# Keeping bf16 copies of weights and inputs in memory for later tiles

## What was changed

Ten pieces of w_in, and the four tiles of x, are written to memory as bf16 by SyncE's queue when they have been loaded for the first time; each later use reads that copy with SyncE's queue, without a cast. First uses, and the two pieces of the memory keys and values (`km`, `vm`), are still loaded by GpSimd's queue with a cast; a slot of the ring is refilled only after its copy has been written. The output weights are cast from memory to memory by GpSimd's queue, in four parts at the events `halo` of the tiles 1 (two parts), 2 and 3, and SyncE loads the result in one transfer at the place in the plan where the four casts stood.

```diff
+    wb_d = nc.dram_tensor("wb_s", [10, P, 8, 512], BF16, kind="Internal").ap()
+    xb_d = nc.dram_tensor("xb_s", [4, P, 8, 512], BF16, kind="Internal").ap()
+    wob_d = nc.dram_tensor("wob_s", [P, 16, 1024], BF16, kind="Internal").ap()
...
+        KEPT = [("xm", 0), ("xm", 1), ("zm", 0), ("zm", 1), ("k", 0), ("v", 0), ("q", 0), ("qc", 0), ("za", 0), ("zc", 0)]
+        def first_use(g):
+            return not any(WL[k][0:2] == WL[g][0:2] for k in range(g))
...
             @block.gpsimd
...
                         w.wait_ge(*bank.is_full((k0, 1 if k0 == "vm" else 4 * p0 + 3, j0)))
+                        if first_use(g - 3) and k0 not in ("km", "vm"):
+                            w.wait_ge(*d_ws[g % 3][g - 3])
...
-                    if kind == "ldw":
+                    if kind == "ldw" and first_use(a[0]):
                         load_weights(*a)
-                    elif kind == "ldx":
+                    elif kind == "ldx" and a[0] < 4:
                         load_x(*a)
+                    elif kind == "halo":
+                        load(d_wos, (a[0],), wob_d[:, 4 * a[0]:4 * a[0] + 4, :], w_out_v[:, 4 * a[0]:4 * a[0] + 4, :])
+                        if a[0] == 1:
+                            load(d_wos, (0,), wob_d[:, 0:4, :], w_out_v[:, 0:4, :])
...
-                    elif kind == "ldwo":
-                        w.wait_ge(*d_cats[3])
-                        w.wait_ge(*hn[3, 3, 3])
-                        w.wait_ge(*bank.is_free(("tr", 3, 3)))
-                        for q4 in range(4):
-                            load(d_wo, (q4,), WO[:, 4 * q4:4 * q4 + 4, :], w_out_v[:, 4 * q4:4 * q4 + 4, :])
             @block.sync
...
+                def keep_weights(g):
+                    w.wait_ge(*(d_w0[3]["w"] if g == 0 else d_w[g % 3][g]))
...
+                    sp.dma_start(out=wb_d[KEPT.index(WL[g][0:2])], in_=WR[g % 3][:]).then_inc(*d_ws[g % 3].inc(g))
+                def load_weights(g):
+                    k0, p0, j0 = WL[g - 3]
+                    w.wait_ge(*bank.is_full((k0, 1 if k0 == "vm" else 4 * p0 + 3, j0)))
...
+                    sp.dma_start(out=WR[g % 3][:], in_=wb_d[KEPT.index(WL[g][0:2])]).then_inc(*d_wb[g % 3].inc(g))
+                def keep_x(n):
+                    w.wait_ge(*d_x[n % 2][n])
+                    sp.dma_start(out=xb_d[n], in_=X[n % 2][:]).then_inc(*d_xs[n % 2].inc(n))
...
+                    if kind == "pj" and a[1] % 4 == 0 and a[3] == 3:
+                        g = wslot(*a[0:3])[0]
+                        if first_use(g) and a[0] not in ("km", "vm"):
+                            keep_weights(g)
+                        if a[0] == "xm" and a[1] == 0:
+                            keep_x(a[2])
+                    elif kind == "ldw" and not first_use(a[0]):
+                        load_weights(*a)
+                    elif kind == "ldx" and a[0] >= 4:
+                        load_x(*a)
+                    elif kind == "ldwo":
+                        w.wait_ge(*d_cats[3])
+                        w.wait_ge(*hn[3, 3, 3])
+                        w.wait_ge(*bank.is_free(("tr", 3, 3)))
+                        w.wait_ge(*d_wos[3])
+                        sp.dma_start(out=WO, in_=wob_d).then_inc(*d_wo.inc("w"))
```

More of the change, by code:

```diff
@@ L452, in build_nc @@
         d_w = [sig("d_w%d" % k, 16) for k in range(3)]
+        d_wb = [sig("d_wb%d" % k, 16) for k in range(3)]
+        d_ws = [sig("d_ws%d" % k, 16) for k in range(3)]
+        d_xs = [sig("d_xs%d" % k, 16) for k in range(2)]
+        d_wos = sig("d_wos", 16)
+        d_xb = [sig("d_xb%d" % k, 16) for k in range(2)]
         d_w0 = [sig("d_w0%d" % c, 16) for c in range(4)]
@@ L559, in project @@
                             w.wait_ge(*d_w0[c]["w"])
+                        elif first_use(g):
+                            w.wait_ge(*d_w[sl][g])
                         else:
-                            w.wait_ge(*d_w[sl][g])
+                            w.wait_ge(*d_wb[sl][g])
                         if kind in ("km", "vm"):
@@ L565, in project @@
                             n, xs = xslot(kind, j)
-                            w.wait_ge(*d_x[xs][n])
+                            w.wait_ge(*(d_x if n < 4 else d_xb)[xs][n])
                         acquire(b, key)
@@ L777, in output @@
                         acquire(b, ("O", i, half))
-                        w.wait_ge(*d_wo[3])
+                        w.wait_ge(*d_wo["w"])
                         w.wait_ge(*d_catl[T // 3][T])
@@ L1346, in load_x @@
                     if n >= 2:
-                        w.wait_ge(*bank.is_full(("zm", 7, n - 2) if n < 6 else ("zc", 3, n - 6)))
-                    load(d_x[n % 2], (n,), X[n % 2][:], xT_v[:, :, 512 * (n % 4):512 * (n % 4) + 512])
+                        w.wait_ge(*bank.is_full(("zm", 7, n - 2)))
+                        w.wait_ge(*d_xs[n % 2][n - 2])
+                    load(d_x[n % 2], (n,), X[n % 2][:], xT_v[:, :, 512 * n:512 * n + 512])
                 def load_pos(j):
@@ L1447, in load_row, with load_x @@
                     sp.dma_start(out=XROW[row_slot(i)], in_=x_d[sl128[i], :]).then_inc(*d_xr[row_slot(i)].inc(i))
+                def keep_weights(g):
+                    w.wait_ge(*(d_w0[3]["w"] if g == 0 else d_w[g % 3][g]))
+                    if g == 0:
+                        for c in range(3):
+                            w.wait_ge(*d_w0[c]["w"])
+                    sp.dma_start(out=wb_d[KEPT.index(WL[g][0:2])], in_=WR[g % 3][:]).then_inc(*d_ws[g % 3].inc(g))
+                def load_weights(g):
+                    k0, p0, j0 = WL[g - 3]
+                    w.wait_ge(*bank.is_full((k0, 1 if k0 == "vm" else 4 * p0 + 3, j0)))
+                    g0 = [k[0:2] for k in WL].index(WL[g][0:2])
+                    w.wait_ge(*d_ws[g0 % 3][g0])
+                    if first_use(g - 3) and k0 not in ("km", "vm"):
+                        w.wait_ge(*d_ws[g % 3][g - 3])
+                    sp.dma_start(out=WR[g % 3][:], in_=wb_d[KEPT.index(WL[g][0:2])]).then_inc(*d_wb[g % 3].inc(g))
+                def keep_x(n):
+                    w.wait_ge(*d_x[n % 2][n])
+                    sp.dma_start(out=xb_d[n], in_=X[n % 2][:]).then_inc(*d_xs[n % 2].inc(n))
+                def load_x(n):
+                    w.wait_ge(*bank.is_full(("zm", 7, n - 2) if n < 6 else ("zc", 3, n - 6)))
+                    w.wait_ge(*d_xs[n % 2][n - 4])
+                    if n < 6:
+                        w.wait_ge(*d_xs[n % 2][n - 2])
+                    sp.dma_start(out=X[n % 2][:], in_=xb_d[n - 4]).then_inc(*d_xb[n % 2].inc(n))
                 def spill_trig(j):
@@ L1488, in _ @@
                     kind, a = ev[0], ev[1:]
-                    if kind == "tra":
+                    if kind == "pj" and a[1] % 4 == 0 and a[3] == 3:
[14 more added lines that the diff above has]
+                        sp.dma_start(out=WO, in_=wob_d).then_inc(*d_wo.inc("w"))
+                    elif kind == "tra":
                         spill_trig(*a)
```

## The computation

```python
proj = x @ w_in
x_m, z_m, q_a, k_a, v_a, z_a, q_c, z_c = _split_cols(proj, IN_SPLITS)

x_conv = jax.nn.silu(_causal_conv(x_m, mlstm_conv_w, mlstm_conv_b))
q_m = _blockdiag(x_conv, mlstm_wq)
k_m = _blockdiag(x_conv, mlstm_wk)
v_m = _blockdiag(x_m, mlstm_wv)
gates = jnp.concatenate([q_m, k_m, v_m], axis=-1) @ mlstm_w_gates + mlstm_b_gates
...
h = _mlstm_chunkwise(heads(q_m), heads(k_m) * (MLSTM_HEAD_DIM ** -0.5), heads(v_m),
                     i_pre, jax.nn.log_sigmoid(f_pre))
...
out_m = (h + mlstm_skip * x_conv) * jax.nn.silu(z_m)
qa = _rotary(q_a.reshape(bsz, s, MOBA_HEADS, MOBA_HEAD_DIM), positions)
ka = _rotary(k_a.reshape(bsz, s, MOBA_HEADS, MOBA_HEAD_DIM), positions)
out_a = _moba_attention(qa, ka, va).reshape(bsz, s, MOBA_WIDTH) * jax.nn.silu(z_a)
out_c = _memory_attention(qc, mem, w_mem_kv).reshape(bsz, s, MEM_WIDTH) * jax.nn.silu(z_c)

mixed = jnp.concatenate([out_m, out_a, out_c], axis=-1) @ w_out
x = _layer_norm(DEEPNORM_ALPHA * x + mixed, ln_g, ln_b).astype(x.dtype)
```

## The kernel as it stood

| | |
|---|---|
| median of 3 runs | 822.25 us (821.12 to 854.91) |
| the profiled execution | 822.44 us, span of its slowest core 820.9 us |
| spans of the cores | 802.6 to 820.9 us |
| TensorE matmul busy | 696.4 us, 85% |
| VectorE, ScalarE, GpSimd busy | 494.2, 411.6, 180.7 us |
| read from memory, written | 134.35 MB, 14.68 MB |

### Its profile

One profiled execution on the slowest core, in us unless ns is written; L12 is line 12 of the kernel. 1 busy time (PEld: TensorE's weight loads), 2 busy tenths in 40 slices (PEclk: granted clock), 3 DMA queues, 4 the chain that ended last, 5 costly groups with the idle time before them and its releaser, 6 DMA issues.

```text
span 820.9 us, 13773 instructions; the slowest of 8 cores (802.6 to 820.9 us)
## 1 busy us (share of the span) xinstructions
PE 696.4 (85%) x3966; PEld 341.2 (42%) x4040; DVE 494.2 (60%) x980; ACT 411.6 (50%) x772; POOL 180.7 (22%) x219
## 2 busy tenths in 40 slices
PE   1699799999989997879657479989899998999785
PEld 0265455555545654544223134434333343333232
DVE  3307556895798587562552067771767742877656
ACT  0334456675766666525846064545545457555300
POOL 8003222353337235522450030001300000000000
PEclk9879899999999999989999599999899999999989
DMA  9993996099449929899879964139321130100131
GB/s 104 184 188 58 139 142 119 13 156 193 92 76 138 172 55 150 152 161 150 133 222 184 175 112 103 53 120 191 61 66 53 52 153 2 46 31 28 52 128 77
DMA packets 68008, 91.99 MB, mean 112 GB/s; under 512 B 6880, under 2 KB 58208, under 8 KB 66912
## 3 DMA queue, kind: packets, MB, share of 16 engines
q0 software_dynamic: 59296, 58.99, 49.6%
q1 hardware_dynamic: 8640, 32.12, 10.9%
HBM read 134.35 MB, written 14.68 MB: 182 GB/s over the span
## 4 chain that ended last, share of the span: by engine, by line
PE 56%; DVE 14%; DMA 12%; issue 8%; ACT 6%; POOL 3%; DVEq 1%; ACTq 0%; POOLq 0%; another core or an unknown queue 0%; SPq 0%
PE ps L577 20%; PE ps L783 11%; DMA arena<-w_in 9%; PE ps L588 3%; DMA arena<-pos 3%; PE ps L741 3%; PE ps L701 3%; PE ps L699 2%; DVE arena L1207 2%; PE ps L571 2%; DVE arena L1064 2%; PE ps L753 1%; DVE arena L1063 1%; POOL arena L1368 1%; POOL arena L1329 1%
## 5 line engine op out<-in xcount | busy, mean ns | idle before, releaser
L577 PE MATMUL ps<-arena 128*128 128x512 bf16 x1104 | 305.8, 395 | 51.0 <-DMA arena<-w_in 28.3
L577 PEld LDWEIGHTS ps<-arena 128*128 128x128 bf16 x1152 | 109.0, 101 | 141.0 <-issue 70.0
L953 ACT ACTIVATE arena<-ps 128x512 bf16<-128x512 f32 x176 | 103.3, 596 | 100.4 <-DVE arena L1207 35.1
L783 PE MATMUL ps<-arena 128*128 128x512 bf16 x500 | 130.5, 393 | 3.9 <-DVE arena L1223 3.2
L1329 POOL DMA_DIRECT2D arena<-w_in x43 | 39.1, 912 | 190.4 <-PE ps L577 184.9
L1207 DVE TENSOR_TENSOR arena<-arena 128x512 f32<-128x512 f32 x108 | 74.3, 688 | 7.2
L909 ACT CAST arena<-ps 128x512 bf16<-128x512 f32 x96 | 55.0, 592 | 39.5 <-PE ps L630 18.2
L783 PEld LDWEIGHTS ps<-arena 128*128 128x128 bf16 x512 | 48.1, 100 | 63.8 <-issue 19.3
L1368 POOL TENSOR_TENSOR arena<-arena 128x512 bf16<-128x512 f32 x32 | 42.8, 1338 | 116.4 <-DVE arena L1064 116.4
L1138 DVE SCALAR_TENSOR_TENSOR arena<-arena,ps 128x257 f32<-128x257 f32 x120 | 52.7, 480 | 24.6 <-PE ps L655 23.4
L843 ACT ACTIVATE arena<-ps 128x512 bf16<-128x512 f32 x64 | 37.5, 594 | 53.3 <-PE ps L577 53.0
(11 more groups left out here) (166 smaller groups left out, 1051.0 us busy)
## 6 DMA issues: line engine op xcount, KB each, us to landing
arena<-w_in POOLq DMA_DIRECT2D x39, 1024.0 KB, 11.4
arena<-x SPq DMA_DIRECT2D x16, 512.0 KB, 3.5
y<-arena SPq DMA_DIRECT2D x16, 512.0 KB, 2.6
arena<-xT POOLq DMA_DIRECT2D x7, 1024.0 KB, 19.0
catm_s<-arena SPq DMA_DIRECT2D x4, 1024.0 KB, 7.8
arena<-catm_s SPq DMA_DIRECT2D x4, 1024.0 KB, 7.6
arena<-w_out POOLq DMA_DIRECT2D x4, 1024.0 KB, 28.1
trig_s<-arena SPq DMA_DIRECT2D x4, 512.0 KB, 7.2
```

Source lines behind the costliest of these rows:

```text
L577: mm = pe.matmul(ps[b][:], WR[sl][:, kc, cs], X[xslot(kind, j)[1]][:, kc, :], start=kc == 0, stop=kc == 7)
L783: mm = pe.matmul(ps[b][:], src, WO[:, kc, half * 512:(half + 1) * 512], start=kc == 0, stop=kc == 15)
L953: act.activation(out=E[:, idx % 4, :], in_=ps[BANK["s", idx]][:], func=AF.Exp, scale=SC128).then_inc(*bank.freed(("s", idx)))
```

## A guess before measuring

The prediction took TensorE as nearly full through the projections, leaving only its waiting for transfers, mostly at the turn to attention, to change. Its terms, -16.4 - 7 - 4 + 6 = -21 us, gave 801 us, range 787 to 816.

## Measured

Slower: a run takes 3.2% more time than it did.

| | before | changed |
|---|---|---|
| median | 822.25 us | 849.39 us |
| ratio, 95% interval | | 1.0322 [1.0302, 1.0343] |
| profiled execution, spans of the cores | 802.6 to 820.9 us | 835.2 to 848.7 us |
| TensorE matmul busy | 696.4 us | 698.0 us |
| read from memory, written | 134.35, 14.68 MB | 102.89, 33.55 MB |

A forecast was written before the change was run, and what follows sets the result against it.

The forecast's parts named there:

- writing the copies: First 110 us: eight megabytes written out, about 22 us of the engines, while first loads still carry the cast; charged +6 us.
- 16.4 us of waiting behind the output weights' casts: Turn to attention: weights behind WO land near 435 us, before they are needed, so TensorE's longest w_in wait goes; -16.4 us.
- 7 us from GpSimd no longer standing in front of the rotation: Turn to attention: GpSimd no longer stands from 414 to 422 us waiting for the spill before rotating the next queries; -7 us.
- The four shorter waits: TensorE's other w_in waits, 11.9 us together: one keeps its cast, the rest give about 4 us as their loads shrink.
- The rival: SyncE's in-order reloads held behind stores, spills or write-outs, start slowed 15 us: whole gain lost, about 828 us; no separate chance.

## Review

### Why the prediction was wrong

The forecast was 801 us, 21 us faster; measured were 849.39 us, 27 us slower. Two steps of its sum failed. What made the kernel slower is the first tile, where a term was mis-sized: writing the copies was charged 6 us, but the write-outs and the first reload beside them cost TensorE 25.1 us on the slowest core, nearly all of the 27.7 us by which it is behind at the end. What kept the forecast gain away is the turn to attention, which was to pay 16.4 + 7 = 23.4 us: the 15.2 us won there were spent by 12.6 lost on the way in and 6.5 lost right after, which the sum did not have. Of the 48 us between forecast and result, the first step is 19 and the second 27.

**The cost of writing the copies, 6 us.** The prediction took the price of a megabyte from the queues' totals, 22 us of all engines for eight megabytes, and spread it over 110 us. Seven were written in the first tile, and three of them go out between 32 and 60 us, when the engines are already full and the loads with a cast stand in one queue. In that stretch the cast queue's volume fell from 3.43 to 1.86 MB. The second x tile landed at 71.7 us instead of 55.7, v behind it at 78.1 instead of 63.4, and TensorE fell 17.4 us behind. With the first tile's copies cut to an eighth of their volume, in the same order and with the same waits, it fell 3.7 us behind there, and the kernel took 834.5 us and not 849.4. With seven writes of full size that no slot waits for, v landed at 79.0 us though it was issued 19 us sooner: it is the traffic, not the slot's wait for the write-out.

**The reload that overtakes.** The prediction took it that a reload in another queue only helps. In the first tile the first reload, and a write-out behind it, ran beside the cast load of the second half of zm, which needed 20.1 us where it had needed 11.7. With SyncE held until that piece had landed, it needed 8.3 us and the kernel took 840.9 us.

No run took both losses out of the first tile without moving them. With the copies written in tile 1, and the casts of the output weights in tiles 2 and 3, the first tile lost nothing, tile 1 lost 20.1 us, and the kernel took 835.1 us.

**The turn: 16.4 us of waiting behind the output weights' casts.** Two thirds of it came. The prediction let the next weights land near 435 us, 7.5 us after their issue in the kernel before, as 4 MB of output weights were to take 11 us. The output weights took 23.7 us, the reload behind them 26.6 us, and TensorE still waited 6.2 us for it. With the output weights alone moved, the load took 27.2 us and TensorE waited 6.1 us.

**The turn: 7 us from GpSimd no longer standing in front of the rotation.** Most of it came: from the issue of the spill to that of the weights it was 13.5 us before, 7.9 us in the changed kernel and 8.2 us with the output weights alone moved. TensorE caught up 15.2 and 15.1 us at the turn in these two, against 23.4 for both terms.

**What the sum had not: the way into the turn and the step after it.** On the way in the changed kernel lost 12.6 us. TensorE waited 8.3 and 6.3 us for loads with a cast, where it had waited 5.9 us once; the second of these loads took 17.1 us beside a reload and a write-out. With the second phase's pieces loaded with a cast, never written nor read back, that load took 11.7 us, the 12.6 us shrank to 4.7, and the kernel took 844.2 us. What of the 12.6 us is the write-outs' traffic and what the waiting for them stays open. The 6.5 us right after the turn are the sine and cosine table that the rotation of the next queries needs: SyncE, which sends in order, issued it at 495 us behind weight and x reloads, and VectorE stood 28.3 us until it had landed. With the tables issued first this step went on every core and the median was 844.2 us, though the profiled execution, at 849.2 us, lost more on the way in and ended only 1.0 us better.

**The four shorter waits, 4 us.** The prediction took one of them for a load that keeps its cast. By the trace before, three of the four do (5.9, 4.6 and 0.5 of the 11.9 us), as they stand before first uses; 0.9 us stood before a reload. 1.7 us were won in tiles 1 to 3.

**The rival.** It named the right two things, a slower start and SyncE's order, at 828 us, with a 15 us slower start that alone was short by 10 us; that the gain at the turn would be spent on the spot was not in it.

The account of the slowest core: 17.4 + 7.7 in the first tile, -1.7 in tiles 1 to 3, +12.6 into the turn, -15.2 at it, +6.5 after it, and 0.4 of smaller steps make the 27.7 us at its end. It compares core 2 before with core 4 after. With each core held against itself, the first tile costs 21.8 to 30.9 us on all eight, but from before the turn to after it seven cores win 1.7 to 7.0 us and core 4, which ends last, loses 10.1.

### What to carry to other kernels

A copy that saves work later is paid for when it is written: look up the share of the transfer engines, and which queue TensorE is waiting on, in just that stretch, not over the span. A second queue does not only add room; here it took transfers from the first (3.43 to 1.86 MB in 28 us), so what is urgent should not share a stretch with what can wait. And a queue that one engine issues in order passes every wait on to what stands behind it, as with the table sent at 495 us that cost 6.5 us, so small urgent loads go first or elsewhere. A copy helps only a later use: see first which of the waits stand before a first use, as 11.0 of 11.9 us did here.

### What the runs showed of the hardware

- The queue of the loads with a cast gives way: filled beside it, SyncE's queue moved 5.34 MB in 28 us while the cast queue fell from 3.43 to 1.86 MB. The packets counted there are small in the one (1.86 MB in 1685, about 1.1 KB each) and large in the other (5.34 MB in 1152, about 4.6 KB).
- Two casts from memory to memory in the cast queue and an x tile ahead of a 1 MB load made it take 34.8 us, with the output weights alone changed; before, without the two casts, it took 10.9 us.
- An eighth of the volume did not make a write-out quick: the first small one took 14.9 us, the full one 16.4, both issued while four earlier transfers of SyncE's queue were in flight and the engines full.
